# Hyena stage of a two-group diffusion layer: the engines' loop over six turns written out as straight code

## The diff under test

The loop of the engines becomes a loop of the program that writes the kernel. The same instructions stand in the same order three times over, for ct = 0, 1 and 2; every wait in them, and the column of the bias that VectorE reads, has a constant in place of a value from a register.

```diff
         def each_turn(engine, batch, both=True):
 
 
             for stage, j in ONLY_FILTER:
                 batch(stage, j, 0, 0, None, 0)
-            with engine.Fori(0, CT - 1) as ct:
+            for ct in range(CT - 1):
                 for order in range(2):
                     for stage, j in BOTH:
                         batch(stage, j, ct, order, ct * 2 + order, ct * 2 + (order + 1))
             for order in range(2):
                 for stage, j in (BOTH, ONLY_CONV)[order]:
                     batch(stage, j, CT - 1, order, 2 * (CT - 1) + order, 2 * (CT - 1) + order + 1)
```

## The program it belongs to

```python
def fft_long_conv(u, k_f, bias):
    L = u.shape[1]
    U = jnp.fft.rfft(u, n=2 * L, axis=1)
    y = jnp.fft.irfft(U * k_f[None], n=2 * L, axis=1)[:, :L]
    return y + u * bias.astype(jnp.float32)

# in trunk_layer
    hy = dwconv1d(hy_in, p['hy_conv_w'], p['hy_conv_b']).astype(jnp.float32)
    v, x1, x2 = jnp.split(hy, 3, axis=-1)
    k_f = hyena_filter_fft(x.shape[1], p['hf_w1'], ...)
    z = x1 * fft_long_conv(v, k_f[:, 0], p['hy_bias'][0])
    z = x2 * fft_long_conv(z, k_f[:, 1], p['hy_bias'][1])
    o_h = z.astype(x.dtype)
```

## Where the time went without the edit

| | |
|---|---|
| median of 3 runs | 3239.38 us (3236.42 to 3240.06) |
| profiled execution, its own time | 3238.71 us |
| its span in the profile | 3236.9 us |
| granted TensorE clock over the span | 0.959 |
| TensorE busy | 2965.0 us (92%) |
| VectorE busy | 1731.3 us (53%) |
| ScalarE busy | 945.9 us (29%) |
| GpSimd busy | 719.8 us (22%) |
| Hyena block, first load issued to last store issued | 707.91 to 1360.99 us |

### One profiled run, no edit

One profiled execution on the slowest core, in us unless ns is written; L12 is line 12 of the kernel. 1 busy time (PEld: TensorE's weight loads), 2 busy tenths in 40 slices (PEclk: granted clock), 3 DMA queues, 4 the chain that ended last, 5 costly groups with the idle time before them and its releaser, 6 DMA issues. The chain is left out here.

```text
span 3236.9 us, 40990 instructions
## 1 busy us (share of the span) xinstructions
PE 2965.0 (92%) x16336; PEld 2584.9 (80%) x16336; DVE 1731.3 (53%) x1976; ACT 945.9 (29%) x1686; POOL 719.8 (22%) x376
## 2 busy tenths in 40 slices
PE   5399999978989899778989999999999998999998
PEld 1288888968888889757778888888888887788886
DVE  6756456535666666555565466456545654422223
ACT  3543434205545444345531100110010012211111
POOL 4523323201222222234412222222222210000000
PEclk8599999989999999989999999999999998999999
DMA  3312122232121211234421110111111014322222
GB/s 134 119 35 77 65 74 77 89 113 109 61 84 59 80 60 61 67 130 150 143 104 54 47 53 33 53 47 38 49 47 53 33 40 155 130 80 75 88 84 72
DMA packets 99671, 252.85 MB, mean 78 GB/s; under 512 B 14639, under 2 KB 62255, under 8 KB 90225
## 3 DMA queue, kind: packets, MB, share of 16 engines
q1 hardware_dynamic: 99540, 250.99, 22.7%
HBM read 174.99 MB, written 75.96 MB: 78 GB/s over the span
## 5 line engine op out<-in xcount | busy, mean ns | idle before, releaser
L1869 PE MATMUL out_up_banks<-xh_rest,up_w_hi 128*128 128x512 f32 (+2 forms) x1408 | 492.6, 350 | 11.1 <-DVE xl_rest L1979 9.0
L1869 PE MATMUL out_up_banks<-xh_rest,up_w_lo 128*128 128x512 f32 (+2 forms) x1408 | 492.9, 350 | 0.0
L1869 PE MATMUL out_up_banks<-xl_rest,up_w_hi 128*128 128x512 f32 (+2 forms) x1408 | 492.6, 350 | 0.0
L2025 DVE SCALAR_TENSOR_TENSOR ffn_hidden<-grid,params,ffn_hidden 128x2048 f32<-128x2048 f32 x176 | 457.7, 2601 | 24.6 <-DVE ffn_hidden L2022 0.2
L2181 PE MATMUL down_banks<-down_hi,down_h_hi 128*128 128x512 f32 x748 | 294.1, 393 | 10.0 <-DVE down_h_lo L2241 4.1
L1869 PEld LDWEIGHTS out_up_banks<-xh_rest,up_w_hi 128*128 128x128 f32 x1408 | 266.0, 189 | 42.5 <-DVE xl_rest L1979 9.8
L346 POOL TENSOR_TENSOR up_w_hi<-up_w_whole,zero 128x1024 fp32r<-128x1024 f32 x44 | 124.2, 2823 | 780.6 <-PE out_up_banks L1869 762.7
L2181 PE MATMUL down_banks<-down_lo,down_h_hi 128*128 128x512 f32 x748 | 292.9, 392 | 0.0
L2181 PE MATMUL down_banks<-down_hi,down_h_lo 128*128 128x512 f32 x748 | 292.7, 391 | 0.0
L372 PE MATMUL in_banks<-xh,in_w_hi 128*128 128x448 f32 (+1 forms) x800 | 290.3, 363 | 0.4 <-DVE xl L241 0.4
L1869 PEld LDWEIGHTS out_up_banks<-xl_rest,up_w_hi 128*128 128x128 f32 x1408 | 265.7, 189 | 30.5
(11 more groups left out here) (253 smaller groups left out, 5668.9 us busy)
## 6 DMA issues: line engine op xcount, KB each, us to landing
hidden_ff_dram<-ffn_hidden SPq DMA_DIRECT2D x22, 1088.0 KB, 4.8
up_w_whole<-w_up_in SPq DMA_DIRECT2D x44, 512.0 KB, 5.2
pre_dram<-in_result SPq DMA_DIRECT2D x16, 1088.0 KB, 4.0
down_h<-hidden_ff_dram SPq DMA_DIRECT2D x88, 192.0 KB, 2.3
wada_late<-w_ada_late_in SPq DMA_DIRECT2D x32, 512.0 KB, 3.5
down_x<-w_down_in SPq DMA_DIRECT2D x22, 512.0 KB, 3.5
in_w_whole<-w_in_in SPq DMA_DIRECT2D x20, 512.0 KB, 3.8
hy_gates<-pre_dram SPq DMA_DIRECT2D x8, 1088.0 KB, 5.0
```

The costliest lines, as they stand in the source:

```text
L1869: last = pe.matmul(out, weight[:, u, k], in_block(value, rest, b, k), start=(k == 0 and j == 0), stop=(k == KM - 1 and j == 2))
L2025: last = nc.vector.scalar_tensor_tensor(out=y, in0=window, scalar=weight, in1=y, op0=ALU.mult, op1=ALU.add)
```

## Timing with the edit

About level: a run takes 0.32% less time than it did.

The kernel with the six turns written out takes 3227.8 us (median of 14 runs, 3224.96 to 3232.09). The kernel before took 3237.93 us in the same series (14 runs, 3234.28 to 3242.61). The ratio is 0.9968 with an interval of 0.996 to 0.9976: 10.1 us less, where 15 were forecast.

A forecast was written before the change was run, and what follows sets the result against it. The prediction took TensorE to bound the Hyena turns, busy for 70.47 of turn 6's 75.47 us. Jumps (12.8 us) plus register arithmetic (2.2) made 15 us off 3239.4, or 3224.4; it predicted 3224.5 us, range 3219 to 3230.

The forecast's parts named there:

- two jumps back of the loop: Ahead of turns 2 and 4: removing the jumps, where TensorE stands idle twice, gains 6.30 + 6.54 = 12.8 us.
- register arithmetic: Ahead of waits in the Hyena loop: constants in place of registers gain some 2 us, entered as 2.2.
- All engines jump, so nothing covers this: At the jumps into turns 2 and 4: no engine's work hides the idle time, so 12.8 us lies on the path.
- the gain in turns 0, 1, 3 and 5: Turns that start without a jump: 0.4 us each from turns 0, 1 and 3, about 1 from turn 5.
- The rival: Six Hyena turns: fetching straight code costs 26 us, gives back 15, about 3250 us; given little, slower by over 0.2% at 0.02.
- The new weights that turns 2 and 4 load: Turns 2 and 4: weight loads, 83 GB/s against 59, may make part of their excess and lessen the gain; no size given.

The follow-up runs named there:

- the two other kernels without a jump of TensorE: Against the kernel before: only ScalarE, VectorE and GpSimd keep the loop, 3224.49 us; three one-pass hardware loops on all engines, none jumping back, 3227.22 us.

## Review

### Why the prediction was right, and in which terms it was not

The forecast was a gain of 15 us, 12.8 for two jumps back of the loop and 2.2 for register arithmetic, and 3224.5 us with a range of 3219 to 3230. The measured 3227.8 us lie in the range; the gain is 10.1 us, with 7.8 to 13.0 by the interval. The gain was forecast 4.9 us too large, and the time misses by 3.3 us only, because the forecast started from 3239.4 us, the median of three runs of the kernel before, which over 14 runs is 3237.93. That part of the closeness is luck.

A turn is one convolution order of one channel tile. The loop ran turns 0 to 5 as three passes of two turns, so it jumped back ahead of turns 2 and 4.

**The main cause is TensorE's jump back to the start of the pass.** In the kernel before, TensorE stood idle at each of the two jumps for 4.3 to 4.4 us with nothing to wait for but its own issue, and then ran part of the next matmuls at the lower clock: behind the first jump the same 29 matmuls took 5.32 us where they take 3.70 at full clock. The turns that began so took 81.77 and 82.01 us, and 75.55 and 75.53 once the loop was gone. With the loop kept on TensorE alone the kernel took 3238.9 us, as before (ratio 1.0003); with it kept on the other three engines and TensorE straight, 3224.49 us (ratio 0.9959). A pass is about 2480 matmuls and weight loads of TensorE. In an added block of loops of known length TensorE jumped back over 240, 720 and 1200 instructions without a break, and stood idle for 1.40 to 1.78 us at each jump over 1680, 2160 and 2480.

**The price of the two jumps in the traced execution was read rightly.** The prediction took turn 6, already straight code with the same list of batches, as the measure for turns 2 and 4, and reckoned 6.30 + 6.54 = 12.8 us. The traces show 6.22 + 6.48 = 12.70. The price is not fixed: with the loop kept on TensorE alone the second jump cost 4.5 us, as no lower clock followed it. And with one of the two jumps left in place the kernel took 3228.1 us where 3232 were expected, no more than with none, although the turn behind that jump took 82.04 us. So the times of whole executions do not resolve a single jump; the lengths of the turns do.

**"All engines jump, so nothing covers this" was wrong in its reason.** The jumps of ScalarE, VectorE and GpSimd lengthened no turn: with their loops kept and TensorE straight, the turns behind the jumps took 75.46 and 75.52 us, and ScalarE ended one instruction at 916.08 us and started the first of the next pass at 916.10. With only those three unrolled nothing was gained (the 3238.9 us above).

**The step that failed is the gain in turns 0, 1, 3 and 5, 2.2 us; they gave none.** Turn 0 took 76.97 us from its first matmul on with registers and 77.01 with constants, turn 1 took 75.88 and 75.92, and turns 3 and 5 together 152.95 and 153.16. The prediction compared turns of the second order (1, 3 and 5) with turn 6, which is of the first, and took the 0.4 us between them for the price of registers. It belongs to the kind of turn: with constants everywhere, turns 1 and 5 take 75.92 and 75.95 us, and turn 6 takes 75.40. The further 1.2 us of turn 5 are lower clock. In the middle of each turn that makes a filter TensorE waits about 3.9 us for VectorE (`taps`), and the clock is low for some microseconds behind the wait. The same matmuls there, in turns 3 and 5 of the kernel before:

```profile
1032.16:1037.24 5.08, 5.08 (x40) 4.76 (x41) 3.78 (x6) 3.47 (x7) 3.38 (x2) 0.66 0.00 0
1190.06:1196.31 6.25, 6.25 (x41) 5.79 (x41) 3.82 (x6) 3.60 (x7) 3.38 (x2) 0.52 0.00 0
```

They took 1.17 us more in turn 5, at a clock of 0.52 where turn 3 had 0.66. In the changed kernel the longer spell of low clock stood in turn 3 (77.21 us), whose code had lost its registers too, so it is not the price of registers. In the traces of the two other kernels without a jump of TensorE it also stood in turn 3 (77.10 us in both), and in one of them once more in turn 6 (76.86); what decides the turn was not found. With one jump left in place, the turns with registers and that with constants were again level (75.90, 75.74 and 75.95 us).

**The rival did not come.** It held that straight code is fetched three times over where the loop kept part of it, and put 3250 us on that. The changed kernel fetched 132 packets of code, the one before 131, and on the queue that follows TensorE's loop 93 against 97. In the block of loops of known length the queue moved 23 packets for the 4960 instructions of two passes over the longest body, and 8 for some 6500 instructions in the three short bodies. So the long loop body had been fetched again on every pass, and the straight code was fetched without a stop that the trace shows. The Trainium skill, "Runtime: NRT & Kernel Launch", section "Instruction fetch mechanics", says that code is fetched ahead in sequence and that a taken branch to code outside the fetched window stalls the engine. The traces agree with both halves, with no idle issue where turn 2 begins in straight code and 4.4 us of it behind the jump. The same section of the Trainium skill gives TensorE room for 2048 instructions; here a jump back over 1680 already cost 1.4 us, so for this kernel the measured bound, between 1200 and 1680, decides.

**The new weights that turns 2 and 4 load, named as a possible part of their excess, played no part.** With the same loads, now at 90 GB/s over the turn where it was 83, these turns take 75.5 us.

**What is left between 12.7 and 10.1 us is not settled.** The two traces differ by 13.8 us over the span, and 13.2 in the Hyena block: 12.7 in turns 2 and 4, 0.7 ahead of turn 0's first matmul, and nearly nothing in the other turns. But the profiled execution of the changed kernel was the fastest of its 14 (3224.96 us, against 3238.71 for the profiled one of the kernel before), and 12.7 lies inside the interval. Three kernels in which TensorE does not jump took 3227.8, 3224.49 and 3227.22 us, which is 10.1, 13.8 and 11.0 below the kernel before in their own series. Spells of lower clock that cost 1 to 3 us sit in different turns in several of the traces (59.60 us at a clock of 0.91 for a last turn that takes 56.45 to 56.49 elsewhere). That the runs spread by some microseconds is seen; that the spells are the whole of the difference was not shown.

### What to carry to other kernels

In these runs a hardware loop on TensorE was free while its body was short and cost at every jump back once it was long; the bound lay between 1200 and 1680 instructions, and a jump beyond it cost 4.5 to 6.5 us in the kernel. Look in the timeline of TensorE at each pass's first matmuls for idle time put down to issue, and then unroll that engine alone: unrolling the short loops of the others gained nothing. When a turn that lacks the suspected cost is used as the measure, take one of the same kind, and compare two of them first, or a longer spell of lower clock passes for a gain.

### What the runs showed of the hardware that was not expected

The cost of the same long jump of TensorE depends on what the DMA engines do: 1.36 to 1.78 us in one stretch in most quiet cases, 1.75 + 2.31 us in one quiet case elsewhere in the code, and 4.01 + 3.80 us beside 408 GB/s of loads. In the Hyena block, where a store of z and a load of gates run at the jump, it was 2.33 + 2.10 us at the first jump of the kernel before, and 1.23 to 2.64 us a stretch over all that were traced. Register waits and branches that are not taken back left no mark in any turn.

An idle stretch is not always the whole price. Behind the first jump of the kernel before the granted clock was 0.68 over 5.32 us, for matmuls that take 3.70 at 1.00. With the loop on TensorE alone the second jump, with 2.05 + 2.37 us of idle time, was followed by no lower clock, and its turn took 80.03 us in place of 81.8 to 82.0.
